# Aligned ring of expert weights, gathers straight from x, first gather among the table's products, and no work for a job that never comes

### What does this kernel compute?

```python
x = x + g1 * _rmsnorm(mix, norm_post_mix)
h2 = _rmsnorm(x, norm_pre_ffn) * (1.0 + sc2) + sh2          # normalised, modulated copy of x
logits = h2 @ w_router + b_router                            # 256 x 32
top_val, top_idx = lax.top_k(logits, 4)
gates = softmax(top_val)
# for each expert e, over the tokens that chose it:
gu = xblk @ w_exp_in[e] + b_exp_in[e]                        # 1024 -> 2048
gate = minimum(gu[:, :1024], 7.0)
up = clip(gu[:, 1024:], -7.0, 7.0)
act = (up + 1.0) * gate * sigmoid(1.702 * gate)
y = act @ w_exp_out[e] + b_exp_out[e]                        # 1024 -> 1024
# summed with the gates over each token's experts, then
x = x + g2 * _rmsnorm(f, norm_post_ffn)
```

### What does the change do?

- `raw`, the ring, is allocated behind `modT`, `gT` and `take` only, so that it starts at a multiple of 2048 bytes in each partition; before, it came behind all the constants and `xl`, `MT`, `rowv` and more.
- `h2` before the experts is no longer made. `take` holds r2 (the reciprocal root of each token) in place of 1, the gather reads `xl`, and the scale and shift along the channels are applied when the gathered tokens leave PSUM: eight activations of 128x64 in place of one of 128x512.
- With that, two of the four rows (four of the eight products of the mixing) go.
- The first job's gather and bias product stand in `project`, among the products for the table.
- Half of the transposed x is evicted by VectorE, half by ScalarE.
- The last job is written out behind the loop, without the next job's fetch, gather, bias and product with slot 0.

```diff
+        modT, gT, take = sb("modT", [P, 48, 2]), sb("gT", [P, TT, P]), sb("take", [P, TT, HALF])
+        raw = sb("raw", [P, RAW, 2048])[:, :, :]
         cst = sb("cst", [P, NCONST])
...
-        raw = sb("raw", [P, RAW, 2048])[:, :, :]
@@ mixing, GpSimd and TensorE
-                    for m in range(8):
+                    for m in range(4):
...
-                                colv[:, m // 2, kt:kt + 4].unsqueeze(2).broadcast_to([P, 4, P]), ALU.mult), S["gdiag_dn"])
+                                colv[:, m // 2 * 3, kt:kt + 4].unsqueeze(2).broadcast_to([P, 4, P]), ALU.mult), S["gdiag_dn"])
@@ project, GpSimd
-            for i in range(TT):
-                pool.wait_ge(S["scaled_ev"], i + 1)
-                step(tt(h2[:, i, :], h2[:, i, :], rows[1], ALU.mult))
-                step(tt(h2[:, i, :], h2[:, i, :], rows[2], ALU.add), S["h2_dn"])
@@ project, TensorE
+            def gather_some(kts, to):
+                for kt in kts:
+                    for i in range(TT):
+                        for h in range(2):
+                            ins = mm(PS[H[h], to, kt * HALF:(kt + 1) * HALF], xl[:, i, kt * P + HALF * h:kt * P + HALF * (h + 1)],
+                                     take[:, i, :], start=i == 0, stop=i == TT - 1)
+                return ins
...
+            pe.wait_ge(bin_loaded, 16)
+            pe.wait_ge(S["bsel0_dn"], 1)
+            for g in range(2):
+                for h in range(2):
+                    ins = mm(PS[H[h], GU + g, :], bsel[H[g], H[h]], bin_[H[g], :], start=True, stop=False, skip_group_check=True)
+            ins.then_inc(S["b0_mm"], 1)
...
+            pe.wait_ge(S["take0_dn"], 1)
+            gather_some(range(0, KT // 2), HG).then_inc(S["ga0_mm"], 1)
...
             ins.then_inc(S["pt_mm"], 1)
+            gather_some(range(KT // 2, KT), 0).then_inc(S["ga0_mm"], 1)
@@ project, ScalarE
-            for i in range(TT):
-                act.wait_ge(S["r2_dn"], i + 1)
-                step(A(h2[:, i, :], xl[:, i, :], ACT.Copy, scale=st[:, i, 4:5]), S["scaled_ev"])
...
+            act.wait_ge(S["ga0_mm"], 1)
+            for q in range(KT // 2):
+                ins = A(hgT[:, q, :], PS[:, HG, q * HALF:(q + 1) * HALF], ACT.Identity, scale=colv[:, 1, q:q + 1], bias=colv[:, 2, q:q + 1])
+            ins.then_inc(S["hg0_ev"], 1)
@@ project, VectorE
+            for i in range(TT):
+                ins = ts(take[:, i, :], k("slots")[:, 0:HALF], pos[:, i, 0:1], r2[:, i, :], ALU.is_equal, ALU.mult)
+            ins.then_inc(S["take0_dn"], 1)
...
+            dve.wait_ge(S["ga0_mm"], 2)
+            for q in range(KT // 2, KT):
+                ins = ts(hgT[:, q, :], PS[:, 0, q * HALF:(q + 1) * HALF], colv[:, 1, q:q + 1], colv[:, 2, q:q + 1], ALU.mult, ALU.add)
@@ experts, ScalarE
-                A(hgT, PS[:, HG, :].rearrange("p (q t) -> p q t", t=HALF), ACT.Copy).then_inc(S["hg_ev"], 1)
+                for q in range(KT):
+                    ins = A(hgT[:, q, :], PS[:, HG, q * HALF:(q + 1) * HALF], ACT.Identity, scale=colv[:, 1, q:q + 1], bias=colv[:, 2, q:q + 1])
+                ins.then_inc(S["hg_ev"], 1)
@@ experts, TensorE (job is called for each i of the loop, and once behind it with last=True)
-                pe.wait_ge(S["take_dn"], i + 2)
-                pe.wait_ge(S["y_ev"], i + 1)
-                gather()
+                if not last:
+                    pe.wait_ge(S["take_dn"], i + 2)
+                    pe.wait_ge(S["y_ev"], i + 1)
+                    gather()
...
-                bias()
-                pe.wait_ge(S["hg_ev"], i + 2)
-                pe.wait_ge(raw_in[0], i * 16 + 32)
-                into(0)
+                if not last:
+                    bias()
+                    pe.wait_ge(S["hg_ev"], i + 2)
+                    pe.wait_ge(raw_in[0], i * 16 + 32)
+                    into(0)
@@ experts, the queue of the weights
-                sp.wait_ge(w_used[0], i + 2)
-                fetch(after, 0)
+                if not last:
+                    after = sp.value_load(jobs[0:1, bass.ds(i + 2, 1)], min_val=0, max_val=NE - 1)
+                    sp.wait_ge(w_used[0], i + 2)
+                    fetch(after, 0)
```

More of the change, by code:

```diff
@@ L175, in build @@
         rowv = sb("rowv", [P, 1, D])
-        colv, gT = sb("colv", [P, 4, KT]), sb("gT", [P, TT, P])
+        colv = sb("colv", [P, 4, KT])
+        hgT, r2 = sb("hgT", [P, KT, HALF])[:, :, :], sb("r2", [P, TT, 1])
+        bsel = sb("bsel", [P, P])[:, :]
         shared = dict(table=table, jobs=jobs, count=count, bin_=bin_, bin_loaded=bin_loaded, rowv=rowv, colv=colv, gT=gT,
+                      take=take, hgT=hgT, r2=r2, bsel=bsel,
                       nc=nc, a=a, k=k, par=par, xl=xl, MT=MT[:, :, :],
@@ L262, in mixing @@
         flat = hT.rearrange("p k t -> p (k t)")
-        grow = [flat[:, i * D:(i + 1) * D] for i in range(3)] + [rowv[:, 0, :]]
+        grow = [flat[:, 0:D], rowv[:, 0, :]]
         gdiag = [flat[:, 3 * D + i * 512:3 * D + (i + 1) * 512].rearrange("p (q n) -> p q n", n=P) for i in (0, 1)]
@@ L550, in row @@
                 def row(m):
-                    if j == KT - 1:
+                    if j == KT - 1 and m < 4:
                         act.wait_ge(S["grow_mm"], m + 1)
@@ L755, in run @@
                         ahead(j + 1, n)
-                    if j == KT - 1 and m is not None:
+                    if j == KT - 1 and m is not None and m < 4:
                         pe.wait_ge(S["gdiag_dn"], m + 1)
@@ L1302, in project @@
 def project(nc, a, k, par, xl, MT, modT, npost, raw, raw_in, arena, PS, zw, cst, zw_loaded, table, jobs, count, bin_,
-            bin_loaded, rowv, colv, gT, **_):
+            bin_loaded, rowv, colv, gT, take, hgT, r2, bsel, **_):
     with ExitStack() as ctx:
@@ L1308, in project @@
         wo = zw.rearrange("p s k c -> p (s k c)").rearrange("p (q n) -> p q n", n=D)
-        rows = [r.take(D) for _ in range(3)] + [rowv[:, 0, :]]
+        rows = [r.take(D) for _ in range(3)]
         sq = r.take(D)
@@ L1362, in _ @@
             for kt in range(KT):
-                ins = mm(PS[:, 0, 0:NE], k("ones"), wr2[:, kt, :], start=kt == 0, stop=kt == KT - 1)
+                ins = mm(PS[:, 7, 0:NE], k("ones"), wr2[:, kt, :], start=kt == 0, stop=kt == KT - 1)
             ins.then_inc(S["base_mm"], 1)
-            pe.wait_ge(S["base_dn"], 1)
             pe.wait_ge(S["wr_dn"], 2)
@@ L1368, in _ @@
                 pe.wait_ge(S["x1_dn"], i + 1)
+                if i == TT - 1:
+                    pe.wait_ge(S["base_dn"], 1)
                 for kt in range(KT):
@@ L1373, in _ @@
             for i in range(TT):
-                pe.wait_ge(S["xt_ev"], 2 * i + 2)
+                pe.wait_ge(S["xt1_ev"] if i else S["xt_ev"], 2)
                 for kt in range(KT):
-                    ins = mm(PS[:, 3 + i, 0:NE], xT[i][:, kt, :], wr1[:, kt, :], start=kt == 0, stop=kt == KT - 1)
+                    ins = mm(PS[:, 3 * (1 - i), 0:NE], xT[i][:, kt, :], wr1[:, kt, :], start=kt == 0, stop=kt == KT - 1)
                 ins.then_inc(S["lg_mm"], 1)
+            pe.wait_ge(bin_loaded, 16)
@@ L1379, in _ @@
+            pe.wait_ge(S["bsel0_dn"], 1)
[3 more added lines that the diff above has]
+            ins.then_inc(S["b0_mm"], 1)
             pe.wait_ge(S["sel_dn"], 2)
-            mm(PS[:, 4, 0:NE], k("before"), sel[:, 0, :], start=True, stop=True)
+            mm(PS[:, 1, 0:NE], k("before"), sel[:, 0, :], start=True, stop=True)
             for n, (w0, w1) in enumerate((("ones", "before"), ("ones", "ones"))):
@@ L1382, in _ @@
                 if n == 0:
[L1383 to L1387 removed]
+                    mm(PS[:, 1, NE:2 * NE], k(w0), sel[:, 0, :], start=True, stop=False)
@@ L1388, in _ @@
+                    mm(PS[:, 1, NE:2 * NE], k(w1), sel[:, 1, :], start=False, stop=True)
+                else:
+                    mm(PS[:, 1, 2 * NE:2 * NE + 1], sel2[:, 0, :], k("ones")[:, 0:1], start=True, stop=False)
+                    ins = mm(PS[:, 1, 2 * NE:2 * NE + 1], sel2[:, 1, :], k("ones")[:, 0:1], start=False, stop=True)
             ins.then_inc(S["pos_mm"], 1)
             pe.wait_ge(S["more_dn"], 1)
-            mm(PS[:, 5, 0:1], k("ebefore")[0:NE, :], more[0:NE, :], start=True, stop=True)
@@ L1391, in _ @@
-            mm(PS[0:1, 6, 0:1], more[0:NE, :], k("ones")[0:NE, 0:1], start=True, stop=True).then_inc(S["start_mm"], 1)
+            mm(PS[:, 2, 0:1], k("ebefore")[0:NE, :], more[0:NE, :], start=True, stop=True)
+            mm(PS[0:1, 3, 0:1], more[0:NE, :], k("ones")[0:NE, 0:1], start=True, stop=True).then_inc(S["start_mm"], 1)
             pe.wait_ge(S["g_dn"], 1)
@@ L1407, in _ @@
             for i in range(TT):
-                o = PS[:, 6, 16 + (TT + i) * EXTRA:16 + (TT + i + 1) * EXTRA]
+                o = PS[:, 3, 16 + (TT + i) * EXTRA:16 + (TT + i + 1) * EXTRA]
                 mm(o, gT[0:NE, i, :], inside[0:NE, :], start=True, stop=True)
```

(94 more changed lines are left out.)

49 lines of the change are left out of this document (22 added, 27 removed).

### What did one profiled run look like?

The page is one execution under the profiler, slowest core; times in us unless marked ns, Lnnn a source line. Parts: engine busy times, 40 slices in busy tenths (PEclk is TensorE's granted clock), DMA queues, the critical chain, the costliest instruction groups (busy, mean ns, idle before and its releaser), DMA issues.

```text
span 1890.3 us, 48163 instructions
## 1 busy us (share of the span) xinstructions
PE 1701.6 (90%) x21266; PEld 886.5 (47%) x21266; DVE 602.2 (32%) x1314; ACT 436.4 (23%) x726; POOL 161.6 (9%) x203
## 2 busy tenths in 40 slices
PE   4889899999999989795899999999999999999996
PEld 2356667676767666653433333333333333333332
DVE  3262747465555646315111111111111111111111
ACT  2224342424243333312011111111111111111111
POOL 0021213121212121302000000000000000000000
PEclk9989999999999999996899999999999999999999
DMA  9651212111111112006599999999999999999995
GB/s 372 253 205 31 67 37 62 48 51 57 53 50 49 58 41 69 14 2 276 208 426 427 428 427 428 428 427 428 427 427 428 427 428 428 427 428 427 427 428 240
DMA packets 75516, 489.74 MB, mean 259 GB/s; under 512 B 9616, under 2 KB 10688, under 8 KB 21488
## 3 DMA queue, kind: packets, MB, share of 16 engines
q1 hardware_dynamic: 75248, 487.49, 63.0%
q0 software_dynamic: 128, 0.11, 0.0%
HBM read 486.52 MB, written 1.05 MB: 258 GB/s over the span
## 4 chain that ended last, share of the span: by engine, by line
PE 22%; DMA 20%; SPq 9%; issue 1%; DVE 0%; ACT 0%; DVEq 0%; ACTq 0%
DMA raw<-in_w_exp 20%; SPq L1551 9%; PE PS L1597 9%; PE PS L1647 7%; PE PS L1581 2%; PE PS L1604 2%; PE PS L1589 1%; PE PS L1635 1%; PE PS L1652 0%; PE PS L1620 0%; DVE MT L1742 0%; DVE MT L1744 0%; ACT MT L1685 0%; DVEq L1541 0%; DVE y L1703 0%
## 5 line engine op out<-in xcount | busy, mean ns | idle before, releaser
L1597 PE MATMUL PS<-raw,hgT 128*64 128x512 f32 x2120 | 494.8, 602 | 50.3 <-DMA raw<-in_w_exp 50.3
L1597 PEld LDWEIGHTS PS<-raw,hgT 128*64 128x64 f32 x2120 | 137.3, 136 | 382.6 <-issue 222.4
L1647 PE MATMUL PS<-raw,actT 128*64 128x512 f32 x1056 | 232.2, 592 | 0.0
L772 PEld LDWEIGHTS PS<-raw 64*64 64x64 f32 x6912 | 152.2, 135 | 59.0 <-issue 43.9
L681 PE MATMUL PS<-arena 128*128 128x256 f32 x640 | 166.3, 398 | 10.4 <-ACT raw L463 10.4
L772 PE MATMUL PS<-raw 64*64 64x64 f32 x6912 | 167.9, 223 | 8.5 <-issue 5.1
L1724 DVE TENSOR_SCALAR gate_half<-PS 128x512 f32<-128x512 f32 x33 | 22.8, 692 | 446.4 <-PE PS L1597 446.4
L1647 PEld LDWEIGHTS PS<-raw,actT 128*64 128x64 f32 x1056 | 75.9, 137 | 150.7 <-issue 150.7
L814 PE MATMUL PS<-raw 64*64 64x128 f32 x2304 | 125.2, 274 | 8.0 <-issue 6.9
L681 PEld LDWEIGHTS PS<-arena 128*128 128x128 f32 x640 | 114.8, 191 | 31.0 <-issue 12.9
L1716 DVE TENSOR_SCALAR back<-cst,now 128x128 f32<-128x128 f32 x66 | 19.9, 344 | 340.7 <-PE PS L1652 340.7
(11 more groups left out here) (306 smaller groups left out, 1762.1 us busy)
## 6 DMA issues: line engine op xcount, KB each, us to landing
raw<-in_w_exp SPq DMA_DIRECT2D x397, 1024.0 KB, 25.0
arena<-in_w_blk SPq DMA_DIRECT2D x67, 512.0 KB, 3.6
raw<-in_w_ada SPq DMA_DIRECT2D x24, 1024.0 KB, 9.8
arena<-in_w_out SPq DMA_DIRECT2D x8, 512.0 KB, 3.6
arena<-in_lora_up SPq DMA_DIRECT2D x8, 192.0 KB, 3.9
arena<-in_ctx SPq DMA_DIRECT2D x2, 512.0 KB, 5.1
xl<-in_x SPq DMA_DIRECT2D x2, 512.0 KB, 7.0
out_x<-MT SPq DMA_DIRECT2D x2, 512.0 KB, 3.1
```

What stands on the lines that cost most here:

```text
L772: ins = mm(out[H[h ^ to], c, :], lhsT[H[h ^ at], c, :], rhs[H[h ^ at], c, :], start=start, stop=stop)
L1597: ins = mm(PS[H[h], GU + g, :], hgT[:, s, :], raw[:, s, cols], start=False, stop=s == KT - 1, skip_group_check=True)
L1647: ins = mm(PS[H[m], Y, :], aT[:, q, H[h]], raw[:, KT + q, cols], start=q == 0 and h == 0, stop=q == 3 and h == 1, skip_group_check=True)
```

### What were the times without the change?

| what | before |
|---|---|
| runs | 1893.92 us median (1888.32 to 1895.59) |
| profiled execution | 1892.1 us, span 1890.3 us, mean granted TensorE clock 0.976 |
| PE busy | 1701.6 us, 90% of the span |
| DVE / ACT / POOL busy | 602.2 / 436.4 / 161.6 us |
| expert weights | 397 transfers of 1024 KB |
| rate in the experts' slices | 426 to 428 GB/s; DMA busy share 1.01 from 1000 to 1800 us |
| time per job, 1000 to 1800 us | 29.4 us; the first jobs after the start take 26.7 us |
| `project` sends for weights | from 863.2 us; the first 12 slots are in the ring at about 895 us |
| last instruction on the table of jobs | 903.91 us (DVE L1515) |
| output transfers issued | 1885.29 us |

### Did it help?

The edit hardly moved the run time (-0.45%).

| | before | after |
|---|---|---|
| median of six runs | 1893.29 us | 1883.52 us (1881.85 to 1888.94) |
| ratio to before | | 0.9955, 95% interval 0.9937 to 0.9973 |
| profiled execution | 1892.1 us, span 1890.3 us | 1881.91 us, span 1880.1 us |
| expert weights | 397 transfers | 396 transfers |
| ACT busy | 436.4 us | 488.4 us |

What follows compares the result with a forecast made beforehand. The weight stream, about 427 GB/s and 29.4 us per job, was taken to bound the kernel. Savings of 12 (way in), 3 (mixing), 2 (end) and 1 (ring alignment) summed to 18 us: 1876 us, range 1867 to 1885.

Steps and rivals of the forecast that it cites:

- The weights' stream sets the pace: Over the experts: weights stream without a gap at 29.4 us per job, TensorE alone needs 26.7, so savings inside jobs gain nothing.
- The rival that these would make the kernel slower: In each job: eight activations delay slot 0's product, 1.3 us over the stream in each of 33 jobs, about 1919 us; slower 0.02.
- VectorE loses about 8 us to GpSimd: Before the experts: four small VectorE operations slowed while GpSimd multiplies h2; without h2 about 8 us come back.
- The gather moved ahead: Before the experts: the first gather, 3.7 us, and VectorE's table copy, memsets and `take` leave the way; counted as 4 us.
- Mixing, 3 us: In the mixing: four of eight row products go, with half the waiting; 3 of 6.8 us counted, as they partly fill gaps.
- End, 2 us: After the last job's slot 7: without gather, bias and slot 0's product, output products follow after about 7.2, not 9.2 us.
- The ring's alignment, 1 us: Over the weight stream: aligning the ring could give up to 4 us; no profile row priced it, 1 us counted.
- way in: Before the first expert product: about 8 us of VectorE time and 4 us from the gather start the stream about 12 us earlier.

### Why was the forecast wrong in its size?

The forecast was 1876 us, 18 us below before; measured were 1883.5 us, some 9 us below by the ratio of 0.9955 (0.9937 to 0.9973). The direction was right and the time lay in the range of 1867 to 1885, but the gain was half of the forecast's, and the 0.45% fell just short of the 0.5% that the forecast gave a chance of 0.91. The main cause of what was gained is the shorter way to the first expert product, 10.7 us; the main cause of what is missing is TensorE's clock in the first job, which took 6.2 us of it back.

(`project` is the stage between the mixing and the experts. A job's weights come in 12 slots of 1 MB, 0 to 7 for the first product and 8 to 11 for the output product. "First job" below is the time from its product with slot 0 to its products with the output weights.)

- **The weights' stream sets the pace, so work saved inside a job is worth nothing.** Right. Two jobs take 58.87 us in both traces, although ScalarE now does eight activations in each job where it did one (436.4 to 488.4 us busy). The rival that these would make the kernel slower did not come about.
- **VectorE loses about 8 us to GpSimd, which come back without h2.** The mechanism is shown, and the size nearly met. The products that choose the experts' places start 31.5 us into `project` before and 23.4 us after. Of these 8.1 us, 7.1 lie in VectorE's work on the logits (13.3 to 6.2 us) and 1.0 ahead of it, where half of the transposed x is now evicted by VectorE. With four GpSimd operations of the old size put back the kernel took 1889.07 us (ratio 0.9998, 0.9982 to 1.0014), so that no gain was left. In its trace each slow VectorE operation ended together with the GpSimd operation beside it, and the first expert product came 4.2 us later. It wasn't 8, since in the changed order one of the four slow operations falls into a wait; of the rest of that run's loss 1.7 us were seen in the last output products at a lower clock, and the remainder isn't placed. SBUF — State Buffer, section "Who interferes with whom", in the Trainium skill says that of a VectorE and a GpSimd instruction that contend for their shared port pair the one that issues first has it for its whole length and the other is blocked; the ends that coincide at 877.1 us agree.
- **The gather moved ahead is worth about 4 us; with that the stream starts 12 us earlier, and the end comes as much earlier.** The start came near: the first expert product was 10.7 us earlier and the first refill 9.0 us, both counted from the start of `project`, with 2.6 us from the moved gather where 4 were counted. The step that failed is the last one: that the earlier start is passed on to the end in full. It took TensorE's durations in the first job as fixed, and put at nothing what the move does to its clock. Before, 3.7 us of dense gather at a granted clock of 0.50 (1.2 GHz) stood directly ahead of slot 0's product, and the clock rose to 1.00 (2.4 GHz) right behind it. After, the gather lies ahead of a 3 us pause, and slot 0's product, the `b_exp_out` products and those with slot 1 and a part of slot 2 run at 0.50, until 914 us: 32.7 us for what took 26.5. The slots are freed that much later, so the stream, too, is delayed. From there to the last job's product with slot 7 it was 917.7 us before and 918.7 after, so the 6.2 us reach the end. With four products that compute nothing put in front, 6.4 us long, the clock was up for slot 0's product, the first job took 26.5 us and all 6.4 us came back. With `b_exp_out`'s products padded from 32 to 128 rows, the clock rose between 900 and 901 us, the first job took 27.3 us and the kernel 1875.28 us (ratio 0.9936, 0.9917 to 0.9956). That the gather was what brought the clock up before is read from the two traces of the old order, which both have 26.5 us; putting it back alone wasn't tried. TensorE: Matmul & The Clock Gate, section "The HAM clock gate", in the Trainium skill says that the throttled clock is the default and activity releases it. The windows of this case show both levels, but agree only in part: from 898 to 914 us TensorE was busy without a gap and stayed at 0.50.
- **Mixing, 3 us.** Not resolved. The end of the mixing came 3.8 us earlier in the one pair of traces. But six traces with the four products have it at 856.6 to 861.8 us, and two with eight products at 859.3 and 861.7: the same code scatters by 5 us, more than the term. The waiting of which half was counted as saved stands ahead of the first product alone, 3.7 us before and 4.3 us after, so it didn't go.
- **End, 2 us.** It gave 2.8 us (9.0 to 6.2 us between slot 7's product and the output products), of which a late slot 6 took back about 1. A slot as late as that (slot 5 or 6, a wait of 1.1 to 2.0 us) is in four more kernels with the last job written out behind the loop, and in a fifth there is none; why wasn't tried.
- **The ring's alignment, 1 us.** It gave 0 against before, and is worth about 16 us in the changed kernel: with the ring alone put back behind the constants that kernel took 1897.34 us (ratio 1.0039, 1.0026 to 1.0051), because the new tensors push it 32 bytes past a multiple of 256. The kernel before had a multiple of 256 by chance; 32 unused bytes ahead of its ring cost it 0.9% (1908.86 us, ratio 1.0089). The changed kernel at a multiple of 256 that is none of 512 was as fast as at one of 2048 (1882.8 us, ratio 0.9947). DMA: Bandwidth & Descriptors, section "How a descriptor splits into AXI transactions", in the Trainium skill describes the split at 256-byte boundaries, with wasted beats where a descriptor doesn't start on one. The boundary agrees. Its size does not follow from one wasted 32-byte beat in a row of 8192 bytes, which as an estimate from that page is 0.4%; measured were 1.7% (59.85 against 58.87 us for two jobs), and the measurement decides.

The terms of the pair of traces together: -3.8 (mixing, scatter) - 10.7 (way in) + 6.2 (clock) + 0.9 (late slot 6 and rounding) - 2.8 (end) = -10.2 us, which is the difference of the spans.

What stays open: when exactly the clock rises. With the same instructions the first job took 32.7, 32.6, 32.3 and 29.5 us in four traces, so the mean gain of padding the rows is known less well than that of one trace.

### What carries over to other kernels?

When work is moved off the critical path from in front of a heavy TensorE stage, look at the granted clock behind it: the moved work may have been what brought the clock up, and the stage's durations are then to be taken at the lower level for as long as the trace shows it. Where a stream of weights binds, check the byte address of its buffer in SBUF modulo 256 after every change of the allocations ahead of it; here 32 bytes cost some 16 us, where the whole change gained 9. GpSimd work that is off the path can still be paid by VectorE, operation by operation.

### What did the runs show of the hardware that was not expected?

- The rate of transfers of 8192 bytes per partition from HBM depends on where they land: 427 to 428 GB/s with a start at a multiple of 256 bytes (18432, 18688 and 54528), 420 to 421 GB/s at 32 bytes past one (54560 and 57632). Other offsets were not tried.
- In the changed kernel TensorE stayed at the granted clock of 0.50 for 16 us of work without a gap (898 to 914 us). In the kernel before it fell from 1.00 back to 0.50 (0.57 in the mean of 918 to 922 us) while it was busy all the time, behind the 32-row products. The trace of that kernel with 32 bytes of padding shows the same fall (0.50 from 916 to 918 us), and so does the one with four extra products ahead of slot 0's (0.50 from 914 to 916 us); with the rows padded to 128 the clock stayed at 1.00 from 901 us on through the first job.
